# A recurrent mixer with its projections ahead of its gates, a layer norm in two fused passes, and loads and the store in another order

## The edit

- Recurrent mixer: the a and i weights of a block become one unit. TensorE follows LRU_ORDER. The convolution's taps read PSUM, and the shifted copy in SBUF is gone. The decay is computed for four 128-feature slices at a time, and the square root's argument as (1 + a*a) * tanh(-log_a), where before it was 2t / (1 + t) with a reciprocal.
- Layer norm: before, VectorE formed ALPHA * x + y and its mean, ScalarE squared, then scaled and shifted it, and VectorE multiplied by g and added b. Now VectorE computes (z - mean) * g and then that times rstd plus b, and ScalarE's last pass is gone. ScalarE's square writes its unused output to the PSUM banks of y.
- Start: the small DMAs (`small`, `pool_w`) go from ScalarE's queue to GpSimd's. The first two weight units are half as wide, the loads of tiles 2 and 3 come after them, and the first projection starts with two blocks over tiles 0 and 1.
- After a layer norm, `first_feats` takes three blocks in halves and the fourth whole.
- The output is stored tile by tile, where before one DMA stored all four.

```diff
+LRU_ORDER = [("u", 0), ("u", 1), ("u", 2), ("ai", 0), ("u", 3), ("ai", 1), ("g", 0), ("ai", 2), ("g", 1), ("ai", 3),
+             ("g", 2), ("g", 3)]
...
-    for c in range(2):
-        for name, base in (("b", 1544), ("c", 2056), ("u", 2568)):
-            cols(("fox", name, c), win, base + 256 * c, 256)
+    cols(("fox", "b", 0), win, 1544, 128)
+    cols(("fox", "b", 1), win, 1544 + 128, 128)
+    cols(("fox", "c", 0), win, 2056, 256)
+    cols(("fox", "u", 0), win, 2568, 256)
+    for name, c, base in (("b", 2, 1544), ("c", 1, 2056), ("u", 1, 2568)):
+        cols(("fox", name, c), win, base + 256, 256)
...
-            for n, (_, src, p, k, w) in enumerate(units):
+
+            def tiles(*ts):
+                for t in ts:
+                    sp.dma_start(X[:, t, :], T["x"][0, tcol(t), :]).then_inc(x_in[t].sem, x_in[t].up("x"))
+
+            tiles(0, 1)
+            for n, (_, srcs, p, k, w) in enumerate(units):
+                if n == 2:
+                    tiles(2, 3)
                 if n >= NSTG:
                     g.wait_ge(*ac.at("hi", n - NSTG))
                     g.wait_ge(*ve.at("lo", n - NSTG))
-                dst = STG[0:p, n % NSTG, 0:k * w].rearrange("p (k n) -> p k n", k=k)
-                sp.dma_start(dst, src).then_inc(landed[n % NSTG].sem, landed[n % NSTG].up("unit", n))
+                dst = STG[0:p, n % NSTG, 0:k * w].rearrange("p (z k n) -> p z k n", z=len(srcs), k=k // len(srcs))
+                for z, src in enumerate(srcs):
+                    sp.dma_start(dst[:, z], src).then_inc(landed[n % NSTG].sem, landed[n % NSTG].up())
+                landed[n % NSTG].name("unit", n)
             for t in range(NT):
                 g.wait_ge(*ve.at("f5", "x", t))
-            sp.dma_start(out[0].rearrange("(t p) n -> p t n", p=128), X[:, :, :]).then_inc(stored.sem, stored.up("out"))
+                sp.dma_start(out[0, tcol(t), :], X[:, t, :]).then_inc(stored.sem, stored.up())
+            stored.name("out")
             g.wait_ge(*stored.at("out"))
...
+            for o, i in small:
+                po.dma_start(o, i).then_inc(small_in.sem, small_in.up())
+            g.wait_ge(*pw_zero.at("zero"))
+            for o, i in pool_w:
+                po.dma_start(o, i).then_inc(small_in.sem, small_in.up())
+            small_in.name("all")
...
-            def first_feats(names, prev, points, until):
-                g.wait_ge(*ve.at(prev, "lo", 1, 1))
+            def first_feats(blocks, prev):
+
+
+                if prev == "start":
+                    halves, turn_at = 2, {2: (2, 3)}
+                elif prev in rms and rms[prev][1]:
+                    halves, turn_at = 4, {2: (2,), 3: (3,)}
+                else:
+                    halves, turn_at = 3, {0: (2,), 2: (3,)}
                 turns[ALL] = 4
-                for lo, hi in ((0, 256), (256, 512)):
-                    if lo:
-                        g.wait_ge(*ve.at(prev, "lo", 3, 1))
-                    for i in range(4):
-                        if not lo and i >= 2:
-                            turn(prev, i)
-                        w = take(names[i // 2])
-                        c = 128 * (i % 2)
-                        b = room(i, until[i]) if not lo else i
+                for part in ([(i, 0, 256) for i in range(halves)], [(i, 256, 512) for i in range(halves)] +
+                             [(i, 0, 512) for i in range(halves, 4)]):
+                    for i, lo, hi in part:
+                        name, c, point, reader = blocks[i]
+                        if hi == 256:
+                            for t in turn_at.get(i, ()):
+                                turn(prev, t)
+                            g.wait_ge(*ve.at(prev, "lo", 1, 1))
+                        else:
+                            if i == 0:
+                                for t in turn_at.get(halves, ()):
+                                    turn(prev, t)
+                            g.wait_ge(*ve.at(prev, "lo", 3, 1))
+                        w = take(name)
+                        b = room(i, reader) if lo == 0 else i
...
+                for name, n in LRU_ORDER[2:]:
+                    w = take(("lru", name, n))
+                    if name == "ai":
+                        g.wait_ge(*ve.at("lru", "ur", 2 * n + 1))
+                        op = lambda k: (L_UR[:, n % 2, 0, k, :], L_UR[:, n % 2, 1, k, :])
                         for j in range(2):
+                            i = 2 * n + j
+                            for gate, point, k0 in (("a", "rg", 0), ("i", "i", 2)):
+                                b = where["lru", gate, i] = pick(ALL, (ac, ("lru", point, i)))
...
-                fn(X[:, t, :], z, ACT.Square, bias=col(1), accum_out=col(2))
+                fn(ybank(t), z.rearrange("p (a n) -> p a n", a=2), ACT.Square, s, "sq", t, bias=col(1), accum_out=col(2))
                 g.wait_ge(*ac.now())
                 fn(col(3), col(2), ACT.Ln, scale=1.0 / D, bias=EPSC[:, 1:2])
                 g.wait_ge(*ac.now())
                 fn(col(2), col(3), ACT.Exp, s, "rs", t, scale=-0.5)
                 if turned is not None:
                     turn(s, turned)
-                g.wait_ge(*ve.at(s, "nb", t))
-                fn(z, z, ACT.Identity, s, "xh", t, scale=col(2), bias=col(3))
...
-                    g.wait_ge(*ve.at(s, "x", t - 2))
+                    g.wait_ge(*ac.at(s, "sq", t - 2))
+                    g.wait_ge(*ve.at(s, "xg", t - 2))
                 v.scalar_tensor_tensor(
                     out=z.rearrange("p (a n) -> p a n", a=2), in0=X[:, t, :].rearrange("p (a n) -> p a n", a=2), scalar=ALPHA,
                     in1=ybank(t), op0=ALU.mult, op1=ALU.add, accum_out=col(0)).then_inc(ve.sem, ve.up(s, "yfree", t))
                 g.wait_ge(*ve.now())
                 ts(col(1), col(0), -1.0 / D, None, ALU.mult, None, s, "mu", t)
-                if t == NT - 1:
-                    affine(s, t - 1)
+                g.wait_ge(*ve.now())
+                g.wait_ge(*bc[0].at(s))
+                stt(X[:, t, :], z, col(1), BC[:, 0, :], ALU.add, ALU.mult, s, "xg", t)
+                if turned is not None:
+                    turn(s, turned)
                 if between:
                     between()
                 g.wait_ge(*ac.at(s, "rs", t))
-                tt(col(3), col(1), col(2), ALU.mult, s, "nb", t)
-                if turned is not None:
-                    turn(s, turned)
-                if t != NT - 2:
-                    affine(s, t)
+                g.wait_ge(*ve.at(s, "xg", t))
+                g.wait_ge(*bc[1].at(s))
+                stt(X[:, t, :], X[:, t, :], col(2), BC[:, 1, :], ALU.mult, ALU.add, s, "x", t)
 
...
-                        uc = L_UC[:, q, j, :]
+                        uc, ps = L_UC[:, n % 3, j, :], P[:, where["lru", "u", i], :]
                         g.wait_ge(*ac.at("lru", "uc", i))
                         for m in (2, 1, 0):
-                            stt(uc, L_US[:, j, m:m + 512], L_CW[:, m, i:i + 1], uc, ALU.mult, ALU.add,
+                            d = 3 - m
+                            stt(uc[:, d:512], ps[:, 0:512 - d], L_CW[:, m, i:i + 1], uc[:, d:512], ALU.mult, ALU.add,
                                 *(("lru", "uc", i) if m == 0 else ()))
                             g.wait_ge(*ve.now())
...
+                def decay(i0):
+                    for i in range(i0, i0 + 4):
+                        g.wait_ge(*ac.at("lru", "a2", i))
+                        stt(L_RG[:, i % 4, :], L_RG[:, i % 4, :], 1.0, L_TM[:, i % 4, :], ALU.add, ALU.mult, "lru", "e2", i)
+
+                def scan(i0):
+                    for i in range(i0, i0 + 4):
+                        g.wait_ge(*ac.at("lru", "sq", i))
+                        tt(L_RG[:, i % 4, :], L_RG[:, i % 4, :], L_Y[:, i, :], ALU.mult)
                         g.wait_ge(*ve.now())
...
-                        v.reciprocal(L_RG[:, j, :], L_RG[:, j, :]).then_inc(ve.sem, ve.up())
-                    for j in range(2):
-                        g.wait_ge(*ve.now())
-                        stt(L_RG[:, j, :], L_TM[:, j, :], 2.0, L_RG[:, j, :], ALU.mult, ALU.mult, "lru", "e2", 2 * n + j)
...
+                def decay(i0):
+                    four = range(i0, i0 + 4)
+                    for i in four:
                         g.wait_ge(*ve.at("lru", "cr", i))
+                        if i0:
+                            g.wait_ge(*ve.at("lru", "h", i - 4))
+                        fn(L_AG[:, i % 4, :], L_RG[:, i % 4, :], ACT.Exp, "lru", "at", i)
+                    for i in four:
+                        if i0:
+                            g.wait_ge(*ve.at("lru", "y", i - 4))
+                        fn(L_TM[:, i % 4, :], L_RG[:, i % 4, :], ACT.Tanh, "lru", "th", i, scale=-1.0)
+                    for i in four:
+                        g.wait_ge(*ac.at("lru", "th", i))
+                        fn(L_RG[:, i % 4, :], L_AG[:, i % 4, :], ACT.Square, "lru", "a2", i)
+                    for i in four:
```

(212 more changed lines are left out.)

146 lines of the change are left out of this document (45 added, 101 removed).

## The program it belongs to

```python
u = conv4(u) + conv_b                    # 4 taps along the tokens
r = sigmoid(u @ w_a + b_a)               # block diagonal, 4 blocks of 256
i = sigmoid(u @ w_i + b_i)
log_a = -8 * softplus(lam) * r
h[t] = exp(log_a)[t] * h[t-1] + sqrt(1 - exp(2 * log_a))[t] * (i * u)[t]
y = (gelu(g) * h) @ w_out
```

## Where the time went without the edit

| | |
|---|---|
| median of three runs | 3756.07 us (3748.49 to 3781.44) |
| profiled execution | 3760.49 us, span 3758.4 us |
| busy PE / DVE / ACT / POOL | 96% / 40% / 33% / 0% |
| granted TensorE clock, mean | 0.966 |
| 885 to 905 us (recurrent mixer) | PE busy 12.08 of 20 us, granted clock 0.83 |
| 930 to 960 us | PE busy 23.66 of 30 us, DVE busy 21.77, clock 0.94 |
| 960 to 990 us | PE busy 24.02 of 30 us, DVE busy 23.07, clock 0.83 |
| 990 to 1020 us | PE busy 17.21 of 30 us, DVE busy 27.56, clock 0.89 |
| 1970 to 2002 us (one layer norm handoff) | PE busy 30.24 of 32 us |
| 3745 us to the end | PE busy 0.00 |

### Profiler output for the unedited kernel

One profiled execution on the slowest core, in us unless ns is written; L12 is line 12 of the kernel. 1 busy time (PEld: TensorE's weight loads), 2 busy tenths in 40 slices (PEclk: granted clock), 3 DMA queues, 4 the chain that ended last, 5 costly groups with the idle time before them and its releaser, 6 DMA issues.

```text
span 3758.4 us, 40262 instructions
## 1 busy us (share of the span) xinstructions
PE 3589.9 (96%) x17809; PEld 3020.4 (80%) x17809; DVE 1502.9 (40%) x1654; ACT 1240.0 (33%) x1797; POOL 16.1 (0%) x33
## 2 busy tenths in 40 slices
PE   6998999998798999999999999999999999999998
PEld 6777788887587888888888878888888888778886
DVE  3534343237843422332235454323422344543333
ACT  2334232226643322232224243222322243432222
POOL 0000000000000000000000000000000000000000
PEclk9989999999899999999999899999999998899999
DMA  4303132222232222332332202322333223013221
GB/s 131 124 24 123 58 107 95 101 84 75 100 112 74 90 91 100 101 101 92 99 101 71 86 1 68 111 91 101 97 97 98 101 69 109 1 34 122 91 101 45
DMA packets 241982, 326.45 MB, mean 87 GB/s; under 512 B 19360, under 2 KB 210944, under 8 KB 241808
## 3 DMA queue, kind: packets, MB, share of 16 engines
q1 hardware_dynamic: 235984, 308.77, 25.3%
q0 software_dynamic: 4064, 14.71, 1.2%
q10 hardware_dynamic: 1760, 0.40, 0.1%
HBM read 321.74 MB, written 2.10 MB: 86 GB/s over the span
## 4 chain that ended last, share of the span: by engine, by line
PE 86%; DVE 7%; ACT 5%; issue 1%; ACTq 0%; DVEq 0%
PE P L447 26%; PE P L449 25%; PE P L448 25%; PE P L568 3%; PE P L547 3%; PE P L452 3%; DVE BIG L1354 1%; ACT XN L908 1%; ACT WR L901 1%; ACT BIG L908 1%; DVE WR L1346 1%; DVE BIG L1363 1%; DVE X L1354 1%; DVE BIG L1698 1%; ACT X L908 1%; DVE HT L1354 1%
## 5 line engine op out<-in xcount | busy, mean ns | idle before, releaser
L1346 DVE TENSOR_TENSOR WR<-STG,WR 128x2048 fp32r<-128x2048 f32 (+4 forms) x303 | 669.1, 2212 | 1453.8 <-ACT WR L901 1453.7
L447 PE MATMUL P<-HT,WR 128*128 128x512 f32 (+1 forms) x3080 | 1142.9, 371 | 43.7 <-DVE WR L1346 22.8
L448 PE MATMUL P<-HT,WR 128*128 128x512 f32 (+1 forms) x3080 | 1137.8, 369 | 0.0
L449 PE MATMUL P<-HT,WR 128*128 128x512 f32 (+1 forms) x3080 | 1137.0, 369 | 0.0
L901 ACT CAST WR<-STG 128x2048 fp32r<-128x2048 f32 (+4 forms) x303 | 556.2, 1842 | 1181.2 <-PE P L449 1181.1
L447 PEld LDWEIGHTS P<-HT,WR 128*128 128x128 f32 x3080 | 586.2, 190 | 144.7 <-DVE WR L1346 24.8
L449 PEld LDWEIGHTS P<-HT,WR 128*128 128x128 f32 x3080 | 585.6, 190 | 97.2
L448 PEld LDWEIGHTS P<-HT,WR 128*128 128x128 f32 x3080 | 586.2, 190 | 96.2
L447 PE MATMUL P<-WR,HT 128*128 128x512 f32 (+1 forms) x1344 | 524.0, 390 | 16.2 <-DVE HT L1354 16.2
L449 PE MATMUL P<-WR,HT 128*128 128x512 f32 (+1 forms) x1344 | 521.3, 388 | 0.0
L448 PE MATMUL P<-WR,HT 128*128 128x512 f32 (+1 forms) x1344 | 521.0, 388 | 0.0
(11 more groups left out here) (157 smaller groups left out, 2603.7 us busy)
## 6 DMA issues: line engine op xcount, KB each, us to landing
STG<-in_w_ffn_gu_dram SPq DMA_DIRECT2D x44, 1024.0 KB, 5.0
STG<-in_ffn_w_gate_dram SPq DMA_DIRECT2D x44, 1024.0 KB, 5.3
STG<-in_ffn_w_up_dram SPq DMA_DIRECT2D x44, 1024.0 KB, 5.3
STG<-in_ffn_w_down_dram SPq DMA_DIRECT2D x44, 1024.0 KB, 4.9
STG<-in_w_ffn_down_dram SPq DMA_DIRECT2D x22, 1024.0 KB, 4.9
STG<-in_w_xkv_dram SPq DMA_DIRECT2D x16, 1024.0 KB, 5.3
STG<-in_ab_w_in_dram SPq DMA_DIRECT2D x12, 1024.0 KB, 6.2
STG<-in_w_in_dram SPq DMA_DIRECT2D x12, 1024.0 KB, 5.2
```

The lines of the kernel that those rows point to most:

```text
L447: pe.matmul(o, lh, rh, start=first, stop=False)
L448: pe.matmul(o, lh, rl, start=False, stop=False)
L449: return pe.matmul(o, ll, rh, start=False, stop=last)
L1346: v.tensor_tensor(WR[0:p, n % NWR, 1, cut], STG[0:p, n % NSTG, cut], WR[0:p, n % NWR, 0, cut].bitcast(F32), ALU.subtract).then_inc(ve.sem, ...
```

## Timing with the edit

Faster: a run takes 1.1% less time than it did.

The changed kernel takes 3722.79 us (median of four executions, 3715.26 to 3723.6), against 3758.02 us for the kernel before (four executions, 3748.49 to 3781.44). By the medians that is 35.2 us or 0.94% less. The ratio of the means is 0.9893, with a 95% interval of 0.9845 to 0.994. The profiled execution took 3723.6 us, its span is 3721.2 us. (In the excerpt of the reference the argument of softplus should read -lam; nothing here hangs on it.)

A forecast was written before the change was run, and what follows sets the result against it. The prediction took TensorE, busy for 96% of the span, as the bound, so only its idle or slow stretches could be won back: 3756 - 30 (mixer) - 14 (start) - 6 (end) - 4 (handoffs) = 3702 us, range 3682 to 3724 us.

The forecast's parts named there:

- the four parts: Stretches where TensorE idles or runs slowly: recurrent mixer 30 us, start 14 us, end 6 us, layer norm handoffs 4 us.
- Recurrent mixer: Between 880 and 1060 us: 26 us saved from 37.3 us of matmul waits, plus 4 us from the clock, total 30 us.
- the last handoff: In the recurrent mixer, the handoff to the output projection, expected to keep about 6 us of waiting.
- weight splits: In the recurrent mixer, splits that VectorE and ScalarE make late, expected to keep some 5 us of waiting.
- The faster clock: In the recurrent mixer, granted clock falls to 0.83 to 0.94 after gaps; fewer gaps should give back 4 us.
- Start: At the kernel's start, the first projection should begin near 16 us, not 33.08 us; 14 us saved after losses.
- What would be lost again: After the earlier first projection, part of the gain goes to a slow clock and waiting for tiles 2 and 3.
- End: After the last normalization pass, one tile's store takes 3 us, not 7 us; fused norm saves about 2 us: 6 us.
- Layer norm handoffs: Six layer norm handoffs, each showing under 2 us of idle TensorE, together give 4 us.

## Review

### Why the prediction was right in direction and range, and off in its sum

The forecast was 3702 us (3682 to 3724), and the kernel took 3722.79 us, faster by 0.94% by the medians and 1.07% by the means. The direction was right. The time lay 1.2 us inside the range, and that was luck: the stretch that lengthened most was not among the terms, and three parts that gained more than forecast made up for a good part of it. The expected gain was 54 us, the measured one 35.2 us.

**The main cause of the measured outcome is the rewritten recurrent mixer.** With it alone put into the old kernel, the time from a fixed point in the output projection ahead of it to its own output projection fell from 261.8 to 223.4 us, 38.4 us, and the profiled span from 3758.4 to 3719.9 us. In the changed kernel the same stretch takes 224.5 us, 37.3 us less. TensorE's waits there fell from 37.3 to 7.9 us, VectorE's busy time from 126.3 to 93.3 us (26.8 us of this are eight deleted reciprocals), and the granted clock rose from 0.90 to 0.97. The pieces of the rewrite (no reciprocals, another order of projections, grouped activation functions, taps from PSUM) were run only together, so how the gain divides among them is not shown.

**The step that failed: the sum took all stages outside the four parts as unchanged.** The first attention, whose code was not touched, took 91.7 us in place of 67.0 us, since TensorE was granted 0.50 of its clock (1.2 of 2.4 GHz) to the end of it, where the profiled execution of the kernel before got the full clock back after some 40 us. These 24.7 us are more than the whole distance of 19 to 21 us between forecast and result. Extra products that kept TensorE busy around and in that attention held the clock at 1.00 and brought the stretch to 55.1 us in both kernels, the changed kernel to 3683.3 us and the kernel before to 3747.75 us. These are 64.4 us apart, so the change is worth more than the forecast 54 us once that clock is out of play; the four parts below, as measured, add up to 61 to 62 us. The warning could have been seen: the profiled execution of before shows a granted clock of 0.50 from 187 to 225 us, and one of its first three executions, 3781.44 us, lay 25 us above the median. Which kind was drawn also set the measured gain: of 28 executions of the kernel before, 13 lie at 3748 to 3763 us and 15 at 3778 to 3795 us, so the changed kernel's median is 34 us below the median of the first group and 63 us below that of the second.

The Trainium skill, in "TensorE: Matmul & The Clock Gate", section "What's actually happening", says that how busy TensorE has been lately decides between the two clock levels, and that the window it goes by runs freely, not from the kernel's start. The runs agree with the first in that denser products held the clock, but the profile's busy time does not tell it: TensorE is listed as busy for 38.00 of 38.00 us at 0.50. Filling only the 6.9 us wait ahead of the attention left the kernel at 3721.88 us. The second would fit that the same kernel comes out in two groups, 3748 to 3763 and 3778 to 3795 us, but no run here shows the window itself.

The parts one by one:

- **Recurrent mixer, forecast 30 us, measured 37 to 38 us.** The mechanism was right, and both of its terms were too small. Of 37.3 us of waits, 11 us were to stay (6 us at the last handoff, 5 us for weight splits), and 7.9 us stayed: 4.4 us at the last handoff, 3.5 us for another operand of VectorE's and none for a weight split. The faster clock was to give 4 us, and TensorE's busy time fell by 8 us.
- **Start, forecast 14 us, measured 5.2 us.** The first projection did begin 15.8 us sooner (17.3 against 33.1 us). What would be lost again was put at 3 us and measured 10.6 us: 1.9 us for tiles 2 and 3, 4.0 us for the split of the fourth weight unit, which finds all three places for split weights taken by the two half-width units and the third, and 4.7 us of longer busy time at a lower clock (0.72 from 48 to 60 us). With the new start alone the old kernel took 3774.55 us; in its profiled execution the first attention ran at 0.50 throughout, for 91.7 us.
- **End, forecast 6 us, measured 9 us.** From a fixed point in the last stage's output projection to the end it takes 107.5 us, before 116.5 us. The last tile's store takes 3.0 us in place of 7.1 us, as forecast. The normalization of the last tile takes 4.6 us (3713.60 to 3718.17 us) in place of 7.7 us (3743.67 to 3751.34 us), 3.1 us less where 2 us had been forecast. The other 1.8 us lie ahead of it.
- **Layer norm handoffs, forecast 4 us, measured about 10 us over the second block.** At its first output projection the changed kernel is 17.9 us ahead of the kernel before (1494.0 against 1511.9 us), at its last 28.3 us (3591.9 against 3620.2 us). TensorE's waits at the handoff near 1980 us, 1.7 us before, are gone. Attention stages in between differ by some us either way, so the split is not exact.

**What stays open** is the tie between the new start and the length of the half clock. By their times, 16 of 36 executions with the old start were of the short kind, in which the full clock comes back within the attention (the kernel before, it with the new mixer alone, and the changed kernel with the old start); with the new start and the attention's products as they were, none of 18 (the changed kernel, it with the wait filled, and the kernel before with the new start alone). But the old start has the long kind too, seen in a trace at 0.50 to the attention's end. No run shows what in the new start would take the short kind away. The attribution by time is inferred, as only six of these executions were traced. On the medians the changed kernel with the old start (3721.92 us) and the changed kernel (3722.79 us) are equal, so no gain of the new start shows in the whole time.

### What to carry to other kernels

Before summing the gains of a change, look at the granted clock of the stages it does not touch: a stretch of small, sparse matmuls that runs at 0.50 can lengthen or shorten by tens of microseconds from one execution to the next, and the comparison of two medians then partly measures which kind was drawn. In a stage in which TensorE waits for gates and scans, put independent projections ahead and drop long VectorE operations from the chain; together these gave 38 us here. Starting sooner gives little (5 of 16 us here) when the first, narrower units hold the places that the next weights need.

### What the runs showed that was not expected

- The half clock lasted through a stage in which the page lists TensorE as busy all the time: 29.00 of 29.00 us at 0.50 with the old start put back. A full busy row is no sign that the clock will return.
- Adding work made the kernel faster: nine products of constants and repeated score products, with values that nobody reads, took 39 us off the changed kernel (3722.79 to 3683.3 us). The nine products alone took nothing off (3721.88 us).
- GpSimd took about 0.5 us to issue each small load, and the 27 small loads were issued by 16.1 us. They were not what held up the start.
